# Attention steps of a ten-stage kernel: the TensorE transposes moved behind the spread and the values of the unit before

## What was changed

In each step TensorE does scores, then spread and values, and then the transposes. The waits go with their operations. No instruction is added or removed, and no other engine's order changes.

```diff
@@ -3016,16 +3016,6 @@
                     if s < 2:
                         for n in range(keep_busy):
                             nc.tensor.matmul(ps[:, 7, :], cx.blk64[:], cx.pos_row[:], start=True, stop=True)
-                    if 0 <= s - 1 < N:
-                        u = s - 1
-                        for h in range(2):
-                            pe.wait_ge(U.exp, 2 * u + h + 1)
-                            if u:
-                                pe.wait_ge(U.copied, 2 * u - 1 + h)
-                            for n in range(slots):
-                                mm = nc.tensor.transpose(ps[:, 4 + h, n * P:(n + 1) * P], S[u % 2][h][:, n * P:(n + 1) * P],
-                                                         cx.ident[:])
-                            mm.then_inc(U.turned, 1)
                     if 0 <= s - 2 < N:
                         u = s - 2
                         pe.wait_ge(U.widened, u + 1)
@@ -3045,6 +3035,16 @@
                                 mm = nc.tensor.matmul(ps[64 * h:64 * h + 64, 6 + u % 2, 0:P], value(i, h, t, n), PT[u % 2][h][:, n, :],
                                                  start=(n == 0), stop=(n == slots - 1))
                         mm.then_inc(U.out, 1)
+                    if 0 <= s - 1 < N:
+                        u = s - 1
+                        for h in range(2):
+                            pe.wait_ge(U.exp, 2 * u + h + 1)
+                            if u:
+                                pe.wait_ge(U.copied, 2 * u - 1 + h)
+                            for n in range(slots):
+                                mm = nc.tensor.transpose(ps[:, 4 + h, n * P:(n + 1) * P], S[u % 2][h][:, n * P:(n + 1) * P],
+                                                         cx.ident[:])
+                            mm.then_inc(U.turned, 1)
```

## What the kernel has to compute

```python
# neighbourhood (16 heads of 64; per query 8 x 16 keys on a 8 x 64 grid)
s = q_i . k_win + bias;  pr = softmax(s);  o = pr . v_win
# dilated (8 heads of 64; three windows merged through their softmax denominators)
s = q . k * Dh ** -0.5 - slope[h] * |pos_q - pos_k|
# latent (8 heads; 64 + 32 channels for the scores, 64 for the values)
s = (q_nope . k_nope + q_rot . k_rot) * 96 ** -0.5
p = softmax(s);  o = p . v
```

## Where the time went without the edit

| what | value |
|---|---|
| median of 3 runs | 3013.02 us (3012.51 to 3015.49) |
| the profiled execution | 3010.71 us, its span 3008.9 us |
| PE busy in the span | 2906.1 us (97%) |
| DVE, ACT, POOL busy | 1765.0, 1313.7, 214.7 us |
| neighbourhood attention | 1134.8 to 1208.3 us |
| first dilated, first latent attention | 1789.7 to 1849.4, 1879.5 to 1943.9 us |
| second dilated, second latent attention | 2448.1 to 2507.9, 2537.0 to 2601.3 us |

### Its profile

The page is one execution under the profiler, slowest core; times in us unless marked ns, Lnnn a source line. Parts: engine busy times, 40 slices in busy tenths (PEclk is TensorE's granted clock), DMA queues, the critical chain, the costliest instruction groups (busy, mean ns, idle before and its releaser), DMA issues. The chain is left out here.

```text
span 3008.9 us, 47845 instructions
## 1 busy us (share of the span) xinstructions
PE 2906.1 (97%) x20088; PEld 2310.8 (77%) x20088; DVE 1765.0 (59%) x2421; ACT 1313.7 (44%) x2015; POOL 214.7 (7%) x353
## 2 busy tenths in 40 slices
PE   8999888999999999999999999999999999999999
PEld 6756777888888786788888875688888865788887
DVE  5357775696864767487784577553333586543332
ACT  4234443442434537443334546654152556553241
POOL 0400000100000111000000212000000212000000
PEclk9999999999999999999999999999999999999999
DMA  5310001556523231365643220023222310123222
GB/s 168 98 62 3 4 3 58 147 176 226 173 86 105 78 111 65 88 203 197 188 130 102 89 86 1 30 86 102 94 96 96 96 60 2 58 85 100 95 98 84
DMA packets 224165, 287.97 MB, mean 96 GB/s; under 512 B 8031, under 2 KB 164103, under 8 KB 217808
## 3 DMA queue, kind: packets, MB, share of 16 engines
q1 hardware_dynamic: 213632, 226.32, 23.8%
q0 software_dynamic: 8448, 54.34, 5.3%
q10 hardware_dynamic: 1872, 4.26, 0.4%
HBM read 280.70 MB, written 2.10 MB: 94 GB/s over the span
## 5 line engine op out<-in xcount | busy, mean ns | idle before, releaser
L240 DVE TENSOR_TENSOR weights_operand<-weights,weights_operand 128x2048 fp32r<-128x2048 f32 x196 | 448.8, 2290 | 450.2 <-ACT weights_operand L234 439.7
L234 ACT CAST weights_operand<-weights 128x2048 fp32r<-128x2048 f32 x196 | 374.0, 1908 | 511.9 <-PE ps L248 505.4
L246 PE MATMUL ps<-ffn_h_high,weights_operand 128*128 128x512 f32 x704 | 274.5, 390 | 2.2 <-PEq L507 2.2
L248 PE MATMUL ps<-ffn_h_high,weights_operand 128*128 128x512 f32 x704 | 273.9, 389 | 0.0
L247 PE MATMUL ps<-ffn_h_low,weights_operand 128*128 128x512 f32 x704 | 273.9, 389 | 0.0
L246 PE MATMUL ps<-mlp_h_high,weights_operand 128*128 128x512 f32 x512 | 200.3, 391 | 2.5 <-DVE mlp_h_low L828 2.1
L248 PE MATMUL ps<-mlp_h_high,weights_operand 128*128 128x512 f32 x512 | 199.3, 389 | 0.0
L247 PE MATMUL ps<-mlp_h_low,weights_operand 128*128 128x512 f32 x512 | 199.2, 389 | 0.0
L246 PE MATMUL ps<-weights_operand,mlp_hid_high 128*128 128x512 f32 x512 | 199.2, 389 | 0.0
L247 PE MATMUL ps<-weights_operand,mlp_hid_high 128*128 128x512 f32 x512 | 199.2, 389 | 0.0
L248 PE MATMUL ps<-weights_operand,mlp_hid_low 128*128 128x512 f32 x512 | 199.2, 389 | 0.0
(11 more groups left out here) (582 smaller groups left out, 6171.9 us busy)
## 6 DMA issues: line engine op xcount, KB each, us to landing
mod_w<-in_w_mod POOLq DMA_DIRECT2D x48, 1024.0 KB, 5.2
weights<-in_ffn_w_up SPq DMA_DIRECT2D x88, 512.0 KB, 5.2
weights<-in_w_mlp_in SPq DMA_DIRECT2D x32, 1024.0 KB, 5.3
weights<-in_w_mlp_out SPq DMA_DIRECT2D x32, 1024.0 KB, 5.0
weights<-in_ffn_w_down SPq DMA_DIRECT2D x24, 768.0 KB, 4.4
weights<-in_mix_w_in SPq DMA_DIRECT2D x13, 1024.0 KB, 5.3
weights<-in_na_w_qkv SPq DMA_DIRECT2D x12, 1024.0 KB, 5.1
weights<-in_w_in SPq DMA_DIRECT2D x12, 1024.0 KB, 5.4
```

The costliest lines, as they stand in the source:

```text
L234: nc.scalar.copy(st.high[s][:], st.raw[s][:]).then_inc(st.high_done, 1)
L240: nc.vector.tensor_tensor(st.low[s][:], st.raw[s][:], st.high[s][:], ALU.subtract).then_inc(st.split_done, 1)
L246: nc.tensor.matmul(out, lh, rh, start=start, stop=False)
L248: return nc.tensor.matmul(out, ll, rh, start=False, stop=stop)
```

## On the chip

The edit hardly moved the run time (+0.24%).

The changed kernel takes 3022.83 us (median of 11 runs, 3017.93 to 3027.39) against 3015.49 (11 runs, 3011.84 to 3020.97) for the kernel before on the same chip: ratio 1.0024, 95% interval 1.0014 to 1.0034, so **7.3 us slower**. That lies in the range of the prediction, 4.8 us above its number, and a little beyond the 0.2% that it called measurable: the case that it gave 0.38. The profiled execution took 3024.37 us, its span 3022.6. PE's busy time grows from 2906.1 to 2914.3 us.

A forecast was written before the change was run, and what follows sets the result against it. It took TensorE as busy nearly throughout, with VectorE setting the dilated step. Dilated +5.0, neighbourhood +1.3 and latent -1.3 sum to +5.0 us on the median 3013.02, so 3018.0 us (chance 0.50); range 3010 to 3023.5.

The forecast's parts named there:

- the case that it gave 0.38: Whole kernel: slower than before by over 0.2%, that is above 3019.05 us; chance 0.38.
- The dilated step: Dilated attentions: TensorE's step grows from 3.21 to 3.37 us, 3.49 with the store wait; +2.5 per stage, +5.0 for two.
- the circle: Dilated attentions: store, spread, next scores, score operation, next store form a loop of 6.98 us over two steps, 3.49 each.
- The unseen boundary: TensorE's change from values to transposes (128*64 to 128*128), not in the trace before: taken as 0.15 us, at most 0.20.
- rival C: Values to transposes costs nothing extra: no change with a small gain, -5.0 us in all, total 3008.0; chance 0.12.
- The latent term: Latent attentions: 0.05 us won per step, 0.15 at the start, end costs 0.2; -1.3 us over two stages.
- The neighbourhood term: Neighbourhood attention: mean step 2.115 us against 2.095, +0.5 over 27 steps, and some +0.8 at the start; sum +1.3.
- Some +0.8: Neighbourhood start: spread waits 0.4 us for POOL's first widened row, plus a fourth change of shape and slower products.
- rival A: Spread waits for the store in every dilated step: step 3.67 us, total 3022.7, slower beyond doubt; chance 0.20.
- B: TensorE, free 0.11 us per dilated step, runs ahead and the spread finds the store done: total 3014.9; chance 0.13.
- D: Waits are real: all 14.0 us of neighbourhood exponential waits go, dilated stages held by VectorE: total 2997.7; chance 0.05.

The follow-up runs named there:

- dilated only: New order in the two dilated attentions alone, order of before elsewhere, against the kernel before: ratio 1.0032; dilated stages 61.22 and 62.49 us.
- the extra product: Kernel before plus one 128-row by 64-column product between scores and transposes of each dilated step, nothing moved: ratio 1.0012, dilated stages 61.70 us.
- before's start alone: Changed kernel, but the neighbourhood attention's first two steps with a spread keep the transposes ahead: ratio 1.0021 against before; neighbourhood stage 74.33 and 74.28 us.
- values ahead of the spread: Scores, values, spread, transposes: in all attentions, ratio 1.0003 against before; in two further kernels only in neighbourhood and latent attentions while there are scores, 1.0002 and 0.9991.
- the second median: Changed kernel unedited, timed again against the kernel before: ratio 1.0040, neighbourhood stage 78.66 us.
- order by stage: Scores, values, spread, transposes in neighbourhood and latent attentions while there are scores, before's order elsewhere: 1.0002 against before; switching back one step earlier, 0.9991.

## Looking back

### Why the prediction was right, and where not

**The dilated step: right, as a number and as a mechanism.** Predicted 3.37 free, 3.49 in the circle, +2.5 per stage; measured 3.37, 3.50, and +2.5 (dilated only, first, 61.22 against 58.73) to +2.8 (62.48 against 59.65), taking stages with the same stretch at 1.2 GHz together. The end costs +0.45 (9.31 from last scores to last store for 8.86), where +0.3 was estimated.

**The unseen boundary: right.** 0.15 was taken, 0.15 is what the rows and the extra product show. The Trainium skill, page TensorEngine Tiling (Array Packing), section Key Properties, has a drain at every change of mode; this trace agrees for the new boundary too, and rival C, which rested on a free one, falls.

**The latent term: right mechanism, too large.** The step gained 0.04 (forecast 0.05) and the first interval 0.19 (4.07 to 3.88; forecast 0.15), but the end cost 0.45 (9.33 for 8.88) where 0.2 had been put: -0.29 per stage for -0.65.

**The neighbourhood term failed.** "With the fourth change the step is 2.15 or 2.08, mean 2.115, without that wait: +0.02 over 27 steps, +0.5" counted blocks of PE only. The store wait that the dilated part worked out in full is the same line of code, and was not tried here. The circle gives 2.135, and with no slack left in it two holds of VectorE lengthen steps to 2.5: +1.6 us over 25 steps. "Some +0.8" for the start had the wait right (0.38 us for POOL's first row, until 1144.23) and not what came with it: the stretch at 1.2 GHz was 6.83 to 13.65 us in the four profiles in which the first spread waits (0.37 to 0.72 us), against 3.41 to 6.83 in five with before's order and 3.41 in two with before's start alone. The three profiles with values ahead of the spread have 3.41 to 6.83 as well, and there PE does not wait at that place although the spread still precedes the transposes. So it goes with the wait; how a wait this short does it is not shown. The stage came out at 76.0 to 78.7 against 72.4 to 73.7.

**The sum.** By the stages the change costs 11 us, of which 5.0 was forecast; by the medians 7.3 in the first comparison and 11.2 (3025.05 against 3013.83) in the second. The medians carry the unchanged stretches too: the neighbourhood attention starts anywhere from 1134.86 to 1144.18 us in these profiles, by instructions that no kernel changes. That 3022.83 lies in the range therefore owes something to luck: with 11 us on top of 3013.02 it would have been 3024, and the second median is 3025.05, both beyond 3023.5. That the median equals rival A's 3022.7 is no support for A: no dilated stage has its steps of 3.67 throughout. B's running ahead shows nowhere either. D was wrong as priced, but its grain of truth (0.12 per neighbourhood step) is what the order by stage collects.

### What to carry to other kernels

A wait that the profile books before an operation is only worth the hole that it leaves on the engine, and moving another operation into it also moves that operation's own waits and its change of array shape. When a step is moved ahead, follow each of its semaphores round once for every loop that shares the code, not only for the one with the largest numbers. Keep operations of one shape together, and let start, steady part and end of a pipeline have orders of their own.

### What the runs showed of the hardware

- At the start of the neighbourhood attention the granted clock falls to 1.2 GHz 2.2 to 4.0 us in, in every profile (PE stands still for 1.55 us ahead of its first transposes in each). It stayed there for 3.41 to 6.83 us in the ten profiles in which PE does not stand still ahead of the first spread, and for 6.83 to 13.65 in the four in which it does; in the 13.65 us of the profile after, PE's records cover 13.27. At 1.2 GHz a step took 3.66 instead of 2.1, so this was worth more than the steps themselves. Why the profile with the longest wait, 0.72, had only 6.83 stays open.
- VectorE is held for 0.28 to 0.30 us at the same reciprocals, every ninth unit (the 3rd, 12th, 21st and 30th), with no releaser shown, in kernels of either order (waits view of the stage before and after: 4 times, 1.1 and 1.2 us). What holds it was not tried.
- Stretches that no kernel changes come in a few lengths: from the first latent to the second dilated stage 502.5 to 502.7, or 504.2 to 504.3 us. A change of 5 us in 3000 is read from its stages first.
